# Projection stage of a hybrid decoder block: copies of token sums, weight loads and the last token sums in another place

## The chip, the cores and the metric

The kernel runs on one NeuronCore of a Trainium2 chip. The metric is the device time of one execution in microseconds; three timed runs give the time before. One more execution was taken by the hardware profiler, and all rows below come from that one. TensorE (PE) multiplies matrices and writes PSUM; VectorE (DVE), ScalarE (ACT) and GpSimd (POOL) work on elements; SyncE (SP) issues most of the DMAs. The engines run side by side and wait for one another by semaphores.

## The reference, cut to what matters

One layer over x of 1024 tokens by 1024 channels, in float32: a token mixer, a layer norm, a mixture of experts, a second layer norm. The change touches only the first product of the mixer and the forget-gate logits:

```python
z = x @ w_in          # w_in: 1024 x 4104
q, k, v, f, glu_a, glu_g, sc_b, sc_c, sc_h = jnp.split(z, IN_SPLITS, axis=-1)
br_att = fox_attention(q, k, v, f + b_forget)       # f: one logit for each of 8 heads
u = glu_a * jax.nn.sigmoid(glu_g)
...
return merged @ w_out
```

## The kernel before, in words

**Two-part numbers.** A float32 operand is split into a high part, made by ScalarE as a rounded copy, and a low part, made by VectorE or GpSimd as operand minus high part. A product is three passes on TensorE: high by high, low by high, high by low.

**Token tiles.** x is loaded by SP in eight tiles of 128 tokens (`load_x`, 512 KB each). TensorE transposes each (`transpose_in`, line 1081) into two PSUM banks; `x_bank` gives tiles 4 and 6 the banks of tile 2, and tiles 5 and 7 those of tile 3. ScalarE copies the high part out (`split_x_in`, line 1601) and VectorE subtracts the low part (line 2014).

**Whole-tile copies.** `x_sum[t]` holds tile t whole, for the first four tiles, the first half of the tokens. GpSimd adds it up for tiles 0 and 1 (`whole_x`, line 823); for tiles 2 and 3 ScalarE copies it out of PSUM (line 1648) and counts `x_kept`. The transposes of tiles 4 and 5 wait for that count, since they overwrite these banks.

**First columns, then pairs.** The first two column tiles of w_in (four weight tiles of 256 KB, `raw(0)` to `raw(3)`) are multiplied in the plain way (`in_mm`, line 1061), first for the first 512 tokens, in between the transposes, and then for the other 512. After them come the forget-gate matmuls (line 1147). All other columns are done in pairs of column tiles with seven products instead of eight for a 2 by 2 block (`pair_mm`, line 1103): rows of the block are the two halves of the input channels, columns the two halves of the tokens. For this, four sums of token blocks are made once (t_raw 0 to 3) for each of four units u, where unit u joins token tiles u and 4 + u; each is split into high and low part (`split_t`, ScalarE line 1559, VectorE line 2047) into the tile ts.

**Who makes the sums.** The first two sums of a unit read tile 4 + u in PSUM and are VectorE's (`x_sums` of VectorE, lines 2039 and 2041). The last two read only SBUF and are GpSimd's (`x_sums` of GpSimd, lines 830 and 831). GpSimd makes then the sums of weight tiles for each pair (`w_sums`, lines 839 to 851) and the low parts of the weights (line 857).

**What sets the order.** Each engine's instructions stand in the program as written; nothing is reordered. An engine that waits holds up all that is behind it. SP's DMAs go in the order of the code. TensorE's waits around the change: tile 6's transposes wait for the first two sums of unit 0 and tile 7's for those of unit 1 (their banks are read there); the second halves wait for all eight low parts of x; the forget-gate matmuls wait for `ADDS0` sums, the first two of unit 3 among them, because they write the banks of tile 7; the pair loop waits for ScalarE's sigmoid of the first columns (`first_out`) and the first weight's low part, and its second product for all of ts.

Of the kernel before, what the change touches and what calls it, by code (L numbers as in the profile page):

```python
# [84 lines left out]
SUMS0, ADDS0 = KEPT + 8, 8  # L85
# [59 lines left out]
def program(nc, x, w_in, b_forget, conv_w, conv_b, conv_ln_g, conv_ln_b, sc_w,  # L145
# [12 lines left out]
    with ctx:  # L158
# [242 lines left out]
        def tiles(b, n=2):  # L401

            return ps[:, b:b + n, :].rearrange("p a (k n) -> p (a k) n", n=P)
# [56 lines left out]

        def added(s, name):

            return ADDS0 + s * UNITS + ADDS.index(name) + 1
# [52 lines left out]
        def _(sp):  # L516

            def load_x(t):
                sp.dma_start(x_raw[:, t, :], x[0, t * P:(t + 1) * P, :]).then_inc(tile_in[t], 16)
# [108 lines left out]
            for t in range(4, TT):  # L628
                load_x(t)
            raw(2)  # L630
            raw(3)
            for lo, hi, src in ((ROW_CONVW, ROW_SCW, conv_w[0]), (ROW_SCW, ROW_CONVB, sc_w[0]), (ROW_CONVB, ROW_LNG, conv_b),
                                (ROW_LNG, ROW_LNB, conv_ln_g), (ROW_LNB, ROW_BGATE, conv_ln_b),
                                (ROW_BGATE, ROWS, b_gate[0].rearrange("n (h w) -> (n h) w", w=W))):
                sp.dma_start(rows[lo:hi, :], src).then_inc(rows_in, 16)
# [168 lines left out]
        def _(pool):  # L804
# [20 lines left out]
            def x_sums(u):  # L825
                pool.wait_ge(c_add, 2 * u + 2)
                wait_x(pool, u)
                if u >= 2:
                    pool.wait_ge(xt_l, TT + 4 * (u - 1))
                nc.gpsimd.tensor_tensor(t_raw[2][u % 2][:], t_raw[1][u % 2][:], x_sum[:, u, 0:KC], ALU.subtract).then_inc(w_sum, 1)  # L830
                nc.gpsimd.tensor_tensor(t_raw[3][u % 2][:], x_sum[:, u, KC:KT], t_raw[1][u % 2][:], ALU.subtract).then_inc(w_sum, 1)

# [46 lines left out]
            for u in range(4):  # L879
                x_sums(u)  # L880
# [173 lines left out]
        def _(pe):  # L1054
# [17 lines left out]
            def transpose_in(t):  # L1072

                if t in (4, 5):
                    pe.wait_ge(xt_l, t - 1)
                    pe.wait_ge(x_kept, t - 3)
                elif t >= 6:
                    pe.wait_ge(c_add, 2 * (t - 5))
                pe.wait_ge(tile_in[t], 16)
                for k in range(KT):  # L1080
                    last = nc.tensor.transpose(tiles(x_bank(t))[:, k, :], x_raw[:, t, k * P:(k + 1) * P], ident[:])
                last.then_inc(xt_t, 1)
# [54 lines left out]
            pe.wait_ge(c_add, 6)  # L1137
# [5 lines left out]
            pe.wait_ge(c_add, ADDS0)  # L1143
# [388 lines left out]
        def _(act):  # L1532
# [21 lines left out]
            def split_t(u, m):  # L1554
                if m < 2:
                    act.wait_ge(c_add, 2 * u + m + 1)
                else:
                    act.wait_ge(w_sum, KEPT + 2 * u + m - 1)
                nc.scalar.activation(ts[:, m, 0, :, u * P:(u + 1) * P], t_raw[m][u % 2][:], ACT.Copy).then_inc(xt_h, 1)
# [43 lines left out]
            def forget(part):  # L1603
                if part == 0:
                    act.wait_ge(f_mm, 1)
                    act.wait_ge(w_sum, SUMS0)
# [38 lines left out]
            split_w(1)  # L1645
            for t in range(KEPT, 4):
                act.wait_ge(xt_l, t + 1)
                nc.scalar.activation(x_sum[:, t], tiles(x_bank(t)), ACT.Copy).then_inc(x_kept, 1)
            split_x_in(4)
# [334 lines left out]
        def _(dve):  # L1984
# [49 lines left out]
            def x_sums(u):  # L2034
# [5 lines left out]
                dve.wait_ge(c_add, 2 * u + 1)  # L2040
                nc.vector.tensor_tensor(t_raw[1][u % 2][:], b[:, KC:KT], t_raw[0][u % 2][:], ALU.subtract).then_inc(c_add, 1)

# [76 lines left out]
            split_w(3)  # L2119
            split_x_in(7)  # L2120
            split_t(0)
            x_sums(2)
            split_t(1)
            dve.wait_ge(wf_ok, 1)
            nc.vector.tensor_tensor(wf_two[:, :, FLO:], wf_raw[:], wf_two[:, :, 0:HEADS], ALU.subtract).then_inc(wf_ok, 1)
            x_sums(3)
            split_t(2)
# [514 lines left out]
```

## Time and profile before

| what | value |
|---|---|
| median of 3 runs | 1590.52 us (1589.45 to 1592.23) |
| the profiled execution | 1588.81 us, of which the span is 1587.2 us |
| TensorE busy | 1528.9 us, 96% of the span |
| VectorE, ScalarE, GpSimd busy | 79%, 57%, 29% |
| granted TensorE clock, mean | 0.989 of full speed |
| pair loop's matmuls (line 1103) on the chain that ended last | 22% |

The time of the profiled execution is 1.6 us more than its span: what lies before the first and after the last instruction of the span. Times in the rows count from the start of the span. A line number is that of the kernel before. "Busy" counts an instruction's time on its engine; a wait is told as idle time in front of an instruction, with what ended it.

### The profile page before, as it was taken

What the parts mean: (1) busy time and instruction counts of PE and PEld (TensorE: products, weight loads), DVE (VectorE), ACT (ScalarE), POOL (GpSimd) and SP (SyncE); (2) the same over time, 40 slices, a digit from 0 to 9 for tenths busy, and PEclk for the clock granted to TensorE, in tenths of its full rate; (3) what the DMA queues carried; (4) which work ended last, traced back from release to release, by engine and by line L of the source; (5) the groups of instructions that cost most, each with busy time, mean ns of one, the idle gap of its engine ahead of it and who ended that gap; (6) DMA issues with size and microseconds to landing.
All of it is one profiled execution on the core that took longest, in us unless ns stands there. A gap on an engine that the chain in (4) does not pass through costs nothing.

```text
span 1587.2 us, 20599 instructions
## 1 busy us (share of the span) xinstructions
PE 1528.9 (96%) x7507; PEld 1275.0 (80%) x7507; DVE 1252.6 (79%) x1553; ACT 907.5 (57%) x1288; POOL 460.2 (29%) x384
## 2 busy tenths in 40 slices
PE   7999999999999999999999997999999999999991
PEld 6788888888888888888888875888888888888880
DVE  6988889785766666645855886999999999999994
ACT  5633333334565555536312335888888888888885
POOL 4988778777112211000001011111111111111122
PEclk9999999999999999999999999999999999999996
DMA  4254352645523332144734668999999999999947
GB/s 162 42 99 93 81 93 81 150 86 149 149 68 108 96 106 81 54 166 120 258 109 150 237 237 296 353 372 386 374 369 369 373 374 368 367 368 361 369 159 229
DMA packets 137537, 335.65 MB, mean 211 GB/s; under 512 B 18321, under 2 KB 87953, under 8 KB 112860
## 3 DMA queue, kind: packets, MB, share of 16 engines
q1 hardware_dynamic: 123564, 304.65, 57.2%
q0 software_dynamic: 13872, 29.68, 6.6%
q8 instruction: 60, 0.98, 0.2%
q14 instruction: 41, 0.34, 0.1%
HBM read 299.90 MB, written 51.68 MB: 222 GB/s over the span
## 4 chain that ended last, share of the span: by engine, by line
PE 90%; DVE 4%; DMA 2%; ACT 1%; issue 1%; POOL 1%; SPq 0%; ACTq 0%; DVEq 0%; POOLq 0%
PE ps L1447 33%; PE ps L1061 27%; PE ps L1103 22%; PE ps L1215 2%; PE ps L1201 2%; PE ps L1458 2%; PE ps L1466 1%; DMA w_raw<-in_w_in 1%; DVE ts L2047 0%; ACT zsq L1978 0%; DMA z_d<-ye,row_half 0%; DVE zout L2609 0%; DMA xg<-x_d,tok_tab 0%; DMA z_d<-ye_last,row_half 0%; PE ps L1192 0%
## 5 line engine op out<-in xcount | busy, mean ns | idle before, releaser
L2543 DVE TENSOR_TENSOR e_lo<-e_raw,e_hi 128x1024 fp32r<-128x1024 f32 x376 | 435.4, 1219 | 15.2 <-ACT e_hi L1886 10.4
L1886 ACT ACTIVATE e_hi<-e_raw 128x1024 fp32r<-128x1024 f32 x376 | 366.0, 1049 | 0.5 <-PE ps L1447 0.5
L1103 PE MATMUL ps<-ts,w_hi 128*128 128x512 f32 x576 | 177.3, 389 | 0.1
L1447 PE MATMUL ps<-e_hi,xe_hi 128*128 128x512 f32 x512 | 163.1, 400 | 4.1 <-DVE e_lo L2543 3.6
L1552 ACT ACTIVATE w_hi<-w_raw 128x512 fp32r<-128x512 f32 x127 | 79.8, 630 | 152.3 <-PE ps L1103 76.4
L1447 PE MATMUL ps<-e_lo,xe_hi 128*128 128x512 f32 x512 | 159.2, 392 | 0.0
L1447 PE MATMUL ps<-e_hi,xe_lo 128*128 128x512 f32 x512 | 159.2, 392 | 0.0
L2092 DVE SCALAR_TENSOR_TENSOR ps<-upad,cols,ps 128x1024 f32<-128x1024 f32 x116 | 148.9, 1284 | 4.4 <-ACT ps L1576 2.7
L1061 PE MATMUL ps<-xt_hi,w_hi 128*128 128x512 f32 x320 | 125.8, 403 | 2.7 <-ACT w_hi L1552 1.7
L1103 PEld LDWEIGHTS ps<-ts,w_hi 128*128 128x128 f32 x576 | 108.1, 188 | 22.8 <-DVE u L2069 0.5
L974 POOL DMA_INDIRECT xg<-x_d,tok_tab x32 | 33.6, 1049 | 309.1 <-PE ps L1458 291.8
L1061 PE MATMUL ps<-xt_hi,w_lo 128*128 128x512 f32 x320 | 122.1, 391 | 0.0
L1061 PE MATMUL ps<-xt_lo,w_hi 128*128 128x512 f32 x320 | 121.9, 391 | 0.0
L1447 PEld LDWEIGHTS ps<-e_hi,xe_lo 128*128 128x128 f32 x512 | 96.4, 188 | 21.3
L1447 PEld LDWEIGHTS ps<-e_lo,xe_hi 128*128 128x128 f32 x512 | 96.4, 188 | 20.9
L1103 PE MATMUL ps<-ts,w_lo 128*128 128x512 f32 x288 | 112.0, 389 | 0.0
L1447 PEld LDWEIGHTS ps<-e_hi,xe_hi 128*128 128x128 f32 x512 | 93.3, 190 | 21.1 <-issue 3.9
L1694 ACT ACTIVATE pt_hi<-ps 128x1024 fp32r<-128x1024 f32 (+3 forms) x64 | 41.7, 651 | 113.3 <-PE ps L1201 113.1
L857 POOL TENSOR_TENSOR w_lo<-w_raw,w_hi 128x512 fp32r<-128x512 f32 x65 | 86.6, 1332 | 31.2 <-ACT w_hi L1552 30.9
L2174 DVE TENSOR_REDUCE rmax<-ps 128x1 f32<-128x1024 f32 (+3 forms) x64 | 48.3, 755 | 58.7 <-PE ps L1192 58.7
L990 POOL DMA_INDIRECT z_d<-ye,tok_tab x28 | 46.7, 1667 | 160.9 <-ACT ye L1906 149.0
L1103 PE MATMUL ps<-xt_hi,w_hi 128*128 128x512 f32 x216 | 84.1, 389 | 0.2 <-POOL w_lo L857 0.2
(396 smaller groups left out, 3375.0 us busy)
## 6 DMA issues: line engine op xcount, KB each, us to landing
e_raw<-in_w_up SPq DMA_DIRECT2D x128, 1024.0 KB, 21.8
e_raw<-in_w_down SPq DMA_DIRECT2D x64, 1024.0 KB, 20.6
w_raw<-in_w_in SPq DMA_DIRECT2D x56, 256.0 KB, 4.7
w_raw<-in_w_gate SPq DMA_DIRECT2D x47, 256.0 KB, 3.3
gate_s<-gates_d SPq DMA_DIRECT2D x22, 512.0 KB, 3.7
gates_d<-gate_t POOLq DMA_DIRECT2D x16, 512.0 KB, 4.0
qkv_d<-qs SPq DMA_DIRECT2D x12, 512.0 KB, 5.5
w_raw<-in_w_branch SPq DMA_DIRECT2D x24, 256.0 KB, 4.6
```

The source lines that it names most:

```text
L857: nc.gpsimd.tensor_tensor(w_lo[:, c % RING], whole(c), w_hi[:, c % RING], ALU.subtract).then_inc(lo_pool, 1)
L974: nc.gpsimd.indirect_dma_start(out=xg[:], out_offset=None, in_=x1_d, in_offset=bass.IndirectOffsetOnAxis(ap=tok, axis=0), bounds_check=SEQ ...
L990: nc.gpsimd.indirect_dma_start(out=z_d, out_offset=bass.IndirectOffsetOnAxis(ap=row, axis=0), in_=ye[:].rearrange("p h n -> p (h n)"), in_ ...
L1061: last = nc.tensor.matmul(o(h, c1 - c0), st(k), mv(k, c0, c1), start=start and k == nk[0] and n == 0, stop=h in stop and k == nk[-1] and n ...
L1103: last = nc.tensor.matmul(ps[:, bank, :], w[:, c % RING, k, :], mv, start=k == 0 and n == 0, stop=k == KC - 1 and n == PASSES - 1)
L1447: last = nc.tensor.matmul(ps[:, banks + h, :], st[:, s, :], w[:, s0 % RSPL, h * HALF:(h + 1) * HALF], start=s == 0 and m == 0, stop=s == n ...
L1552: nc.scalar.activation(w_hi[:, c % RING], whole(c), ACT.Copy).then_inc(hi_ok, 1)
L1694: nc.scalar.activation(pt_hi[n % 2][:, 0:ntiles(r), (r % 2) * P:(r % 2 + 1) * P], tiles(4)[:, 0:ntiles(r), :], ACT.Copy).then_inc(pt_h, 1)
L1886: nc.scalar.activation(e_hi[:, (UPT + s) % RSPL, :], e_raw[r][:, s % 2, :], ACT.Copy).then_inc(e_h, 1)
L2092: link(nc.vector.scalar_tensor_tensor(flat(4), src, col(ROW_CONVW + j, i), flat(4), ALU.mult, ALU.add))
L2174: nc.vector.tensor_reduce(rmax[:, n % 2:n % 2 + 1], s_bank(n)[:, 0:ntiles(ORDER[n % TT]) * P], AX.X, ALU.max, negate=True).then_inc(max_ok, 1)
L2543: nc.vector.tensor_tensor(e_lo[:, sp_, :], e_raw[raw_slot(b, s)][:, s % 2, :], e_hi[:, sp_, :], ALU.subtract).then_inc(e_all, 1)
```

## The change: what it does

Three things in the first 50 us of the program. On ScalarE the copies of tiles 2 and 3 into x_sum stand ahead of the split of weight tile 1. On SP's queue the weight tiles 2 and 3 stand ahead of token tiles 6 and 7. The last two sums of each unit go from GpSimd to VectorE (`x_sums_2`), and one counter, `c_add`, counts all sixteen sums in VectorE's order (`T_ORDER`, `summed`).

```diff
--- before.py
+++ after.py
@@ -82,7 +82,8 @@
 KB = 1024
 PASSES = 3
 KEPT = 2
-SUMS0, ADDS0 = KEPT + 8, 8
+SUMS0, ADDS0 = KEPT, 16
+T_ORDER = [(_u, _m) for _u, _ms in ((0, (0, 1)), (1, (0, 1)), (0, (2, 3)), (1, (2, 3)), (2, (0, 1, 2, 3)), (3, (0, 1, 2, 3))) for _m in _ms]
 LN_D = 5
 ZH = HALF + 1
 POOL9 = 3
@@ -458,6 +459,10 @@
 
             return BANKS[(s * UNITS + j) % len(BANKS)]
 
+        def summed(u, m):
+
+            return T_ORDER.index((u, m)) + 1
+
         def added(s, name):
 
             return ADDS0 + s * UNITS + ADDS.index(name) + 1
@@ -625,10 +630,12 @@
                 load_x(t)
             raw(0)
             raw(1)
-            for t in range(4, TT):
-                load_x(t)
+            load_x(4)
+            load_x(5)
             raw(2)
             raw(3)
+            load_x(6)
+            load_x(7)
             for lo, hi, src in ((ROW_CONVW, ROW_SCW, conv_w[0]), (ROW_SCW, ROW_CONVB, sc_w[0]), (ROW_CONVB, ROW_LNG, conv_b),
                                 (ROW_LNG, ROW_LNB, conv_ln_g), (ROW_LNB, ROW_BGATE, conv_ln_b),
                                 (ROW_BGATE, ROWS, b_gate[0].rearrange("n (h w) -> (n h) w", w=W))):
@@ -822,14 +829,6 @@
                 pool.wait_ge(xt_l, t + 1)
                 nc.gpsimd.tensor_tensor(x_sum[:, t], xt_hi[:, :, rows_], xt_lo[:, :, rows_], ALU.add).then_inc(w_sum, 1)
 
-            def x_sums(u):
-                pool.wait_ge(c_add, 2 * u + 2)
-                wait_x(pool, u)
-                if u >= 2:
-                    pool.wait_ge(xt_l, TT + 4 * (u - 1))
-                nc.gpsimd.tensor_tensor(t_raw[2][u % 2][:], t_raw[1][u % 2][:], x_sum[:, u, 0:KC], ALU.subtract).then_inc(w_sum, 1)
-                nc.gpsimd.tensor_tensor(t_raw[3][u % 2][:], x_sum[:, u, KC:KT], t_raw[1][u % 2][:], ALU.subtract).then_inc(w_sum, 1)
-
             def w_sums(s, m):
                 if m == 1:
                     pool.wait_ge(raw_in[1], 16 * (s + 2))
@@ -876,8 +875,6 @@
 
             for t in range(KEPT):
                 whole_x(t)
-            for u in range(4):
-                x_sums(u)
             for m in (1, 2, 3):
                 w_sums(0, m)
             for c in range(FIRST, FIRST + 3):
@@ -1075,7 +1072,7 @@
                     pe.wait_ge(xt_l, t - 1)
                     pe.wait_ge(x_kept, t - 3)
                 elif t >= 6:
-                    pe.wait_ge(c_add, 2 * (t - 5))
+                    pe.wait_ge(c_add, summed(t - 6, 1))
                 pe.wait_ge(tile_in[t], 16)
                 for k in range(KT):
                     last = nc.tensor.transpose(tiles(x_bank(t))[:, k, :], x_raw[:, t, k * P:(k + 1) * P], ident[:])
@@ -1134,13 +1131,13 @@
             for c in range(FIRST):
                 in_mm(c, HALVES[1:]).then_inc(w_used, 1)
             pe.wait_ge(rows_in, 16 * 6)
-            pe.wait_ge(c_add, 6)
+            pe.wait_ge(c_add, summed(2, 1))
             for j in range(CT):
                 last = nc.tensor.transpose(ps[:, 4, j * ROWS:(j + 1) * ROWS], rows[:, j * P:(j + 1) * P], ident[0:ROWS, 0:ROWS])
             last.then_inc(cols_ok, 1)
             pe.wait_ge(wf_ok, 2)
             pe.wait_ge(consts, 9)
-            pe.wait_ge(c_add, ADDS0)
+            pe.wait_ge(c_add, summed(3, 1))
             for k in range(KT):
                 for w, v in ((FLO + HEADS, xt_hi), (HEADS, xt_lo))[::1 if k == 0 else -1]:
                     for h, c0, c1 in HALVES:
@@ -1552,10 +1549,7 @@
                 nc.scalar.activation(w_hi[:, c % RING], whole(c), ACT.Copy).then_inc(hi_ok, 1)
 
             def split_t(u, m):
-                if m < 2:
-                    act.wait_ge(c_add, 2 * u + m + 1)
-                else:
-                    act.wait_ge(w_sum, KEPT + 2 * u + m - 1)
+                act.wait_ge(c_add, summed(u, m))
                 nc.scalar.activation(ts[:, m, 0, :, u * P:(u + 1) * P], t_raw[m][u % 2][:], ACT.Copy).then_inc(xt_h, 1)
 
             def keep(s):
@@ -1603,7 +1597,7 @@
             def forget(part):
                 if part == 0:
                     act.wait_ge(f_mm, 1)
-                    act.wait_ge(w_sum, SUMS0)
+                    act.wait_ge(c_add, ADDS0)
                     nc.scalar.activation(fe[:], flat(6)[FLO:FLO + HEADS, :], ACT.Identity, bias=bf[:]).then_inc(f_act, 1)
                 elif part == 1:
                     act.wait_ge(f_mm, 2)
@@ -1642,10 +1636,10 @@
             for t in range(4):
                 split_x_in(t)
             split_w(0)
-            split_w(1)
             for t in range(KEPT, 4):
                 act.wait_ge(xt_l, t + 1)
                 nc.scalar.activation(x_sum[:, t], tiles(x_bank(t)), ACT.Copy).then_inc(x_kept, 1)
+            split_w(1)
             split_x_in(4)
             split_w(2)
             split_x_in(5)
@@ -2037,8 +2031,13 @@
                 if u >= 2:
                     dve.wait_ge(xt_l, TT + 4 * (u - 1))
                 nc.vector.tensor_tensor(t_raw[0][u % 2][:], b[:, 0:KC], x_sum[:, u, 0:KC], ALU.subtract).then_inc(c_add, 1)
-                dve.wait_ge(c_add, 2 * u + 1)
+                dve.wait_ge(c_add, summed(u, 0))
                 nc.vector.tensor_tensor(t_raw[1][u % 2][:], b[:, KC:KT], t_raw[0][u % 2][:], ALU.subtract).then_inc(c_add, 1)
+
+            def x_sums_2(u):
+                dve.wait_ge(c_add, summed(u, 1))
+                nc.vector.tensor_tensor(t_raw[2][u % 2][:], t_raw[1][u % 2][:], x_sum[:, u, 0:KC], ALU.subtract).then_inc(c_add, 1)
+                nc.vector.tensor_tensor(t_raw[3][u % 2][:], x_sum[:, u, KC:KT], t_raw[1][u % 2][:], ALU.subtract).then_inc(c_add, 1)
 
             def split_t(u):
                 for m in range(4):
@@ -2117,13 +2116,17 @@
             x_sums(1)
             split_x_in(6)
             split_w(3)
+            x_sums_2(0)
             split_x_in(7)
+            x_sums_2(1)
             split_t(0)
             x_sums(2)
+            x_sums_2(2)
             split_t(1)
             dve.wait_ge(wf_ok, 1)
             nc.vector.tensor_tensor(wf_two[:, :, FLO:], wf_raw[:], wf_two[:, :, 0:HEADS], ALU.subtract).then_inc(wf_ok, 1)
             x_sums(3)
+            x_sums_2(3)
             split_t(2)
             split_t(3)
             first_out()
```

SP's queue at the start of the program, before; x_raw are token tiles, w_raw weight tiles, rows and wf_raw small parameters.

```order
L519 DMA x_raw<-in_x 128x1024 x4
L540 DMA w_raw<-in_w_in 128x4x128 x2
L519 DMA x_raw<-in_x 128x1024 x4
L540 DMA w_raw<-in_w_in 128x4x128 x2
L635 DMA rows<-in_conv_w 31x512
```

The same place after the change.

```order
L524 DMA x_raw<-in_x 128x1024 x4
L545 DMA w_raw<-in_w_in 128x4x128 x2
L524 DMA x_raw<-in_x 128x1024 x2
L545 DMA w_raw<-in_w_in 128x4x128 x2
L524 DMA x_raw<-in_x 128x1024 x2
L642 DMA rows<-in_conv_w 31x512
```

Weight tiles 2 and 3 moved past token tiles 6 and 7; all else stands as it stood.

VectorE from the low part of tile 6 to the first sums of unit 2, before; t_raw_54, 56, 58 and 60 are the four sums of units 0 and 2, and 55, 57, 59 and 61 those of units 1 and 3.

```order
L2014 TENSOR_TENSOR xt_lo<-ps,xt_hi 128x8x128 [waits xt_h]
L2032 TENSOR_TENSOR w_lo<-w_raw,w_hi 128x512 [waits hi_ok]
L2014 TENSOR_TENSOR xt_lo<-ps,xt_hi 128x8x128 [waits xt_h]
L2047 TENSOR_TENSOR ts<-t_raw_54,ts 128x4x128 [waits xt_h]
L2047 TENSOR_TENSOR ts<-t_raw_56,ts 128x4x128 [waits xt_h]
L2047 TENSOR_TENSOR ts<-t_raw_58,ts 128x4x128 [waits xt_h]
L2047 TENSOR_TENSOR ts<-t_raw_60,ts 128x4x128 [waits xt_h]
L2039 TENSOR_TENSOR t_raw_54<-ps,x_sum 128x512 [waits xt_l,x_kept]
L2041 TENSOR_TENSOR t_raw_56<-ps,t_raw_54 128x512 [waits c_add]
```

The same place after the change.

```order
L2008 TENSOR_TENSOR xt_lo<-ps,xt_hi 128x8x128 [waits xt_h]
L2026 TENSOR_TENSOR w_lo<-w_raw,w_hi 128x512 [waits hi_ok]
L2039 TENSOR_TENSOR t_raw_58<-t_raw_56,x_sum 128x512 [waits c_add]
L2040 TENSOR_TENSOR t_raw_60<-x_sum,t_raw_56 128x512
L2008 TENSOR_TENSOR xt_lo<-ps,xt_hi 128x8x128 [waits xt_h]
L2039 TENSOR_TENSOR t_raw_59<-t_raw_57,x_sum 128x512 [waits c_add]
L2040 TENSOR_TENSOR t_raw_61<-x_sum,t_raw_57 128x512
L2046 TENSOR_TENSOR ts<-t_raw_54,ts 128x4x128 [waits xt_h]
L2046 TENSOR_TENSOR ts<-t_raw_56,ts 128x4x128 [waits xt_h]
L2046 TENSOR_TENSOR ts<-t_raw_58,ts 128x4x128 [waits xt_h]
L2046 TENSOR_TENSOR ts<-t_raw_60,ts 128x4x128 [waits xt_h]
L2033 TENSOR_TENSOR t_raw_54<-ps,x_sum 128x512 [waits xt_l,x_kept]
```

Two subtractions stand ahead of tile 7's low part and two behind it; in the same way two more follow the first sums of units 2 and 3.

## Rows read from the trace of the kernel before

**Rows 1.** Waits of TensorE, whole span: total us, times, longest.

```profile
PE ps L1103 <- POOL w_lo L857: 0.2, 1, 0.2
```

**Rows 2.** TensorE in order of time: start, us, instruction, idle before it.

```profile
9.52 1.09 PE L1081 MATMUL ps<-ident,x_raw 128*128 128x128 f32 x8 [0.30 <-DMA x_raw<-in_x]
...
16.15 1.06 PE L1081 MATMUL ps<-ident,x_raw 128*128 128x128 f32 x8 [1.73 <-ACT x_sum L1648]
...
21.61 1.03 PE L1081 MATMUL ps<-ident,x_raw 128*128 128x128 f32 x8
22.82 0.50 PE L1061 MATMUL ps<-xt_hi,w_hi 128*128 128x512 f32 x1 [0.17 <-DVE w_lo L2032]
...
27.48 0.50 PE L1061 MATMUL ps<-xt_hi,w_hi 128*128 128x512 f32 x1 [0.77 <-DVE w_lo L2032]
...
41.72 0.65 PE L1147 MATMUL ps<-xt_hi,wf_two 128*40 128x512 f32 x2
...
49.48 0.47 PE L1103 MATMUL ps<-xt_hi,w_hi 128*128 128x512 f32 x1 [0.15 <-POOL w_lo L857]
```

**Rows 3.** ScalarE in order of time.

```profile
14.51 0.63 ACT L1552 ACTIVATE w_hi<-w_raw 128x512 fp32r<-128x512 f32 x1 [2.33 <-DMA w_raw<-in_w_in]
15.05 1.92 ACT L1648 ACTIVATE x_sum<-ps 128x1024 f32<-128x1024 f32 x2
...
21.39 0.63 ACT L1552 ACTIVATE w_hi<-w_raw 128x512 fp32r<-128x512 f32 x1 [3.12 <-DMA w_raw<-in_w_in]
...
43.19 1.28 ACT L1540 ACT_TABLE_LOAD   x1
...
45.41 0.62 ACT L1552 ACTIVATE w_hi<-w_raw 128x512 fp32r<-128x512 f32 x1
```

**Rows 4.** Issues on SP, tiles 4, 5: start, us; landing; DMA shares, 0 to 30.

```profile
4.06 0.56 SPq L519
x_raw<-in_x SPq DMA_DIRECT2D x1, 512.0 KB, 11.7
4.66 0.70 SPq L519
x_raw<-in_x SPq DMA_DIRECT2D x1, 512.0 KB, 12.4
DMA  0057997799995246789999985522221111011258
```

**Rows 5.** VectorE in order of time.

```profile
15.17 0.69 DVE L2032 TENSOR_TENSOR w_lo<-w_raw,w_hi 128x512 fp32r<-128x512 f32 x1 [1.00 <-ACT w_hi L1552]
...
27.81 1.23 DVE L2014 TENSOR_TENSOR xt_lo<-ps,xt_hi 128x1024 fp32r<-128x1024 f32 x1 [0.38 <-ACT xt_hi L1601]
28.95 2.49 DVE L2047 TENSOR_TENSOR ts<-t_raw,ts 128x512 fp32r<-128x512 f32 x4
...
32.88 4.67 DVE L2047 TENSOR_TENSOR ts<-t_raw,ts 128x512 fp32r<-128x512 f32 x4
37.47 0.21 DVE L2125 TENSOR_TENSOR wf_two<-wf_raw,wf_two 128x64 fp32r<-128x64 f32 x1
...
38.38 0.69 DVE L2041 TENSOR_TENSOR t_raw<-ps,t_raw 128x512 f32<-128x512 f32 x1
38.99 12.59 DVE L2047 TENSOR_TENSOR ts<-t_raw,ts 128x512 fp32r<-128x512 f32 x8
```

**Rows 6.** GpSimd in order of time.

```profile
20.94 1.28 POOL L830 TENSOR_TENSOR t_raw<-t_raw,x_sum 128x512 f32<-128x512 f32 x1 [7.31 <-DVE t_raw L2041]
...
33.04 1.67 POOL L830 TENSOR_TENSOR t_raw<-t_raw,x_sum 128x512 f32<-128x512 f32 x1 [4.47 <-DVE t_raw L2041]
...
42.47 1.74 POOL L839 TENSOR_TENSOR w_s<-w_raw 128x512 f32<-128x512 f32 x1
```

**Rows 7.** The first pair's last weight load: its issue on SP, its landing time.

```profile
29.22 0.52 SPq L550 DMA_DIRECT2D w_raw<-in_w_in  x1
DMA to landing us min/median/max: 5.4/5.4/5.4
```

## The prediction

> **What bounds the kernel now.** I read the waits of TensorE first, over the whole span. The projection's pair loop (line 1103) has one wait in all of it, 0.2 us long, at its very start [rows 1]. From its first matmul at 49.48 us TensorE therefore runs the loop at its own pace, and a change ahead of 49.48 can only move that start: every microsecond there goes one for one to the end. Second I read TensorE in order of time from 9 to 50 us [rows 2]. The reader is to see how few holes there are: 1.73 us ahead of token tile 4's transposes (16.15), 0.17 and 0.77 us ahead of the products that need weight tiles 2 and 3 (22.82 and 27.48), and 0.15 us ahead of the pair loop. Together 2.82 us, 0.18% of the run: more than that cannot be won here. Third come ScalarE [rows 3] and the DMA landings [rows 4], which say what stands behind those holes, and last VectorE and GpSimd [rows 5, 6], which say what the moved sums cost.
>
> My sum is made on the profiled execution: 1588.81 us, of which 1587.2 us are span. The median of the three timed runs is 1.71 us above it, and the difference that I find is put on the median.
>
> **Token sums ahead of the second weight split (ScalarE).** Before, the two copies of tiles 2 and 3 (x_sum, 1.92 us for both) stand behind the split of weight tile 1, which waits 2.33 us for its DMA until 14.51; they start at 15.05 [rows 3]. The first ends near 16.1, and tile 4's transposes, which reuse tile 2's PSUM banks, start at 16.15. With the order turned round, the copies fill that wait: ScalarE is free from 14.51 - 2.33 = 12.2, each takes 0.96, and they are done by 14.1, before the weight arrives at 14.5. So the split itself loses nothing, and the copy is off the path by 3 us. But the transposes also need tile 4 itself: issued at 4.06, landed 11.7 us later, at 15.76 [rows 4]. All DMAs up to tile 5 keep their order, so this landing stays. What is late next is thus the DMA: transposes at 15.76 + 0.08 = 15.84, a gain of 0.31 of the 1.73 us. The pieces that follow (the third pass, tile 5 landing at 4.66 + 12.4 = 17.06, weight tile 1) have slack, so TensorE asks for tile 6 at 21.61 - 0.31 = 21.30.
>
> **Weight tiles 2 and 3 ahead of token tiles 6 and 7 (SP queue).** Weight tile 2 was taken up by ScalarE at 21.39 as it landed [rows 3]; token tiles come 1.3 us apart (15.76, 17.06) [rows 4], so tile 7 landed near 19.7 and a weight tile took 1.7 us. That is the lower price, 3.4 for two. The upper one is the first pair of weight tiles: token tile 3 arrived at 9.5 (the transposes at 9.52) [rows 2], weight tile 1 at 14.5: 5.0 for two, and the row of DMA shares dips there (5, 2, 4 tenths in the slices from 9.0 to 11.25 us) [rows 4]. Now tile 6 comes behind both: 17.06 + 3.4 + 1.3 = 21.8 at best, 17.06 + 5.0 + 1.3 = 23.4 at worst. I take 21.9, since all twelve transfers are the same and the last of them should land when it did. TensorE, ready at 21.30, then waits until 21.98, which is 0.37 later than before. This eats the gain of tile 4.
>
> In return the two holes for weight tiles close. Weight tile 2 lands near 18.8, is split by ScalarE and VectorE by 21.3, and is needed at 23.0. Weight tile 3 lands by 20.6; its second split is on VectorE behind tile 6: transposes end at 23.0, copy 1.0, subtraction 1.23, split 0.69 [rows 5], done by 26.0; needed at 26.9. So the products with weight tile 3 start at 27.48 + 0.37 - 0.17 - 0.77 = 26.91, 0.57 us earlier than before. The second halves keep this lead (tile 7's low part is done at 29.2, needed at 29.8), and TensorE would reach the forget-gate matmuls at 41.72 - 0.57 = 41.15.
>
> **The last sums on VectorE.** Eight subtractions of 128x512 leave GpSimd (1.28 us alone [rows 6]) and enter VectorE's queue. None stood there before; the nearest row is another subtraction of that size with both inputs in SBUF, 0.69 us alone [rows 5], in a row 0.62 (four in 2.49). A pair with its own semaphore wait I put at 1.33 us; bounds are 1.25 and, with GpSimd at work beside it, 3.1. The forget-gate matmuls use the banks of tiles 5 and 7, so they wait for the first two sums of unit 3. Before, these were done at 39.07, 2.65 us ahead of 41.72: slack. Now VectorE does, from tile 7's low part at 29.1 on: last sums of unit 1 (1.33), split of unit 0 (2.42), first sums of unit 2 (1.42), its last sums (1.33), split of unit 1 (2.42 alone), the small gate weight (0.2), first sums of unit 3 (1.42): 10.54, so 39.65, if GpSimd is quiet.
>
> It is not. Its sums are gone, so it begins the weight sums of the first pair when their last tile lands. That load went out at 29.22, 1.80 after weight tile 3's second split, and took 5.4 us [rows 7]; it now lands near 26.0 + 1.8 + 5.4 = 33.2, where before GpSimd came to it only at 42.47 [rows 6]. So three weight sums run from 33.2, beside VectorE instructions with two inputs in SBUF. What that costs is in the rows: the four splits from 28.95 took 2.49 with GpSimd idle, the four from 32.88 took 4.67 beside two GpSimd sums (from 33.04), the eight from 38.99 took 12.59 beside a row of GpSimd instructions of 1.74, some seven [rows 5, 6]. Both come to 1.09 us on VectorE for each GpSimd instruction: (4.67 - 2.49) / 2, and (12.59 - 2 x 2.49) / 7. The first weight sum falls beside first sums that read PSUM, which costs nothing; two others fall into the chain: 2.2 us (bounds one and three: 1.1 and 3.3). First sums of unit 3 are done at 41.85, the forget-gate matmuls start at 41.9: a wait of 0.75 that was not there, and 0.17 later than before.
>
> The Trainium skill, page "SBUF — State Buffer", section "Who interferes with whom", speaks against this part: a VectorE instruction with two SBUF inputs and a GpSimd instruction that reads SBUF exclude one another for the whole instruction. By that rule each GpSimd instruction would cost VectorE its full 1.28 and the sum would end 0.4 us later, at 1590.9; the trace has the conflict but at 1.09.
>
> **Up to the pair loop.** The gate matmuls take 7.6 us (41.72 to 49.33), so TensorE is at the loop at 49.5. It needs ScalarE's sigmoid and GpSimd's low part of the first weight. Unit 3's last sums end at 43.2; ScalarE's split 0.63, then table load and sigmoid as before (43.19 to 45.41, 2.2), the weight's high part 0.62, GpSimd 1.3 to 1.75 [rows 3, 6]: 48.4. In hand 1.1, and the hole of 0.15 goes. Splits of units 2 and 3 end near 50, needed at 52.3. If that cover is gone, each microsecond late costs one.
>
> **Sum.** -0.31 (tile 4), +0.68 (tile 6), -0.94 (weight tiles 2 and 3), +0.74 (forget gate waits for VectorE), -0.15 (loop start): +0.02 us, no change. Forecast 1590.5 us.
>
> **Rivals.**
> - TensorE's gains are kept: tile 6 lands by 21.2 and only one weight sum hits the chain. Then -0.31 - 0.94 - 0.15 = -1.4 and the gate's sums are done at 40.3, in time: 1589.1. For it: TensorE's pieces have no other limit. Against it: even the cheaper landing rows give 21.8.
> - Slower: tile 6 at 23.4 and three weight sums in VectorE's chain. Tile 6's lateness passes to VectorE as +1.4 (its subtraction, weight split and tile 7 follow it), so the gate's sums end at 39.65 + 1.4 + 3.3 = 44.35 and the gate matmuls start 2.6 late: 1593.1. It decides once those sums end after 41.72. For it: the first weight pair did cost 5.0 us. A still longer gap in the DMAs (3.2 us for each weight tile) would add 1.5.
> - The change does all it says: tile 4 is there earlier and every hole closes, -2.8, 1587.7. Against it is tile 4's landing at 15.76.
>
> **How the numbers follow.** Forecast 0.45, gains kept 0.25, slower rival 0.20, everything closes 0.04, something else 0.06. The two nearest rivals give 1589.1 to 1593.1; the three runs of before spread 1.1 below and 1.7 above their median, so the range is 1588.4 to 1593.6. 0.2% is 3.2 us, about what a measurement of this kernel can tell from no change. Faster by more needs more than all holes: 0.05. Slower by more needs the slower rival with the longer DMA gap or a late loop start: 0.10. Within it: 0.85.
>
> **What would show it.** In the changed profile: transposes of tile 4 near 15.8, waiting for a DMA and not for x_sum; a new wait of tile 6's transposes for its DMA until about 22; no waits for weight tiles 2 and 3; weight sums on GpSimd from about 33 instead of 42.5; a new wait ahead of the forget-gate matmuls for a VectorE sum near 41.9; the pair loop at 49.5 and none of its waits after that. I am wrong if the loop starts more than 1.5 us away from 49.5, or if the time after it changes.

## The result, and the profile after

The changed kernel took 1593.36 us (median of 20 runs, 1591.85 to 1600.38), the kernel before beside it 1590.49 us (20 runs, 1587.36 to 1594.41). The ratio is 1.0021, with a 95% interval of 1.0014 to 1.0028: slower by 3.3 us (2.2 to 4.5), where no change was forecast. The medians lie 2.9 us apart; a ratio is estimated from the single runs and can differ from the quotient of the medians by 0.1%. The time lies inside the range of the prediction, but its side was the one given a chance of 0.10. The profiled execution took 1592.91 us with a span of 1591.3 us.

TensorE's waits over the changed kernel's span (who waited, for whom: total us, times, longest us; the 10.4 holds 4.62 us at the very start, which the kernel before has too, 4.58), then TensorE in order of time (start, us, what, idle before it and what ended it). Line numbers of TensorE are three less than before.

```profile
PE ps L1078 <- DMA x_raw<-in_x: 10.4, 3, 4.9
...
PE ps L1144 <- DVE t_raw L2035: 0.6, 1, 0.6
```

```profile
15.45 1.06 PE L1078 MATMUL ps<-ident,x_raw 128*128 128x128 f32 x8 [0.87 <-DMA x_raw<-in_x]
...
20.68 0.39 PE L1058 MATMUL ps<-xt_hi,w_lo 128*128 128x512 f32 x1
26.00 1.94 PE L1078 MATMUL ps<-ident,x_raw 128*128 128x128 f32 x8 [4.93 <-DMA x_raw<-in_x]
27.59 0.78 PE L1058 MATMUL ps<-xt_hi,w_hi 128*128 128x512 f32 x1
28.17 0.63 PE L1058 MATMUL ps<-xt_lo,w_hi 128*128 128x512 f32 x1
...
31.59 1.03 PE L1078 MATMUL ps<-ident,x_raw 128*128 128x128 f32 x8
...
47.28 0.62 PE L1144 MATMUL ps<-xt_hi,wf_two 128*40 128x512 f32 x2 [0.64 <-DVE t_raw L2035]
...
54.67 0.39 PE L1100 MATMUL ps<-xt_hi,w_hi 128*128 128x512 f32 x1
```

Against [rows 2] three small holes are gone (0.17 and 0.77 for weight tiles 2 and 3, 0.15 at the pair loop), the one ahead of tile 4 has shrunk from 1.73 to 0.87, and two are new: 0.64 ahead of the forget-gate matmuls, and 4.93 ahead of token tile 6. Behind the large one the rows show a second loss: eight transposes take 1.94 us instead of 1.03, a matmul of 128x512 lasts 0.63 us (at 28.17) instead of 0.39 (at 20.68). The stretches say why (start and end, length, time busy and instructions of each engine, then TensorE's granted clock, the DMA engines' busy share, GB/s):

```profile
22.00:24.00 2.00, 0.00 (x0) 0.00 (x0) 1.97 (x3) 0.00 (x0) 0.00 (x0) 0.81 0.22 65
24.00:26.00 2.00, 0.00 (x0) 0.03 (x1) 0.14 (x1) 0.00 (x0) 0.00 (x0) 0.50 0.25 73
26.00:28.00 2.00, 2.00 (x9) 2.00 (x10) 0.00 (x0) 0.02 (x1) 0.00 (x0) 0.50 0.14 36
28.00:30.00 2.00, 2.00 (x6) 1.52 (x6) 0.96 (x1) 1.52 (x2) 0.00 (x0) 0.50 0.13 33
30.00:32.00 2.00, 2.00 (x12) 1.65 (x11) 2.00 (x4) 0.00 (x0) 0.00 (x0) 0.98 0.17 49
```

While TensorE stood idle its granted clock went from 1.00 to 0.50, that is from 2.4 to 1.2 GHz, and stayed there until about 30 us.

The 5.19 us by which the loop starts later (54.67 against 49.48) split by the starts of four instructions. The transposes of tile 6 start at 26.00 instead of 21.61: 4.39. From there to tile 7's transposes it takes 5.59 us; before it took 4.07 (to 25.68): 1.52 more. From there to the forget gate 15.69 instead of 16.04, and on to the loop 7.39 instead of 7.76: 0.72 won. 4.39 + 1.52 - 0.72 = 5.19.

Why tile 6 is late stands on SP's queue and in the landings. First the changed kernel's issues (start, us until the next can go), then, of the issues of weight tiles 2 (5.42) and 3 (6.14) and token tiles 6 (9.46) and 7 (13.13), the time to landing:

```profile
3.89 1.49 SPq L524 DMA_DIRECT2D x_raw<-in_x  x2
5.42 4.00 SPq L545 DMA_DIRECT2D w_raw<-in_w_in  x2
9.46 4.27 SPq L524 DMA_DIRECT2D x_raw<-in_x  x2
```

```profile
w_raw<-in_w_in SPq DMA_DIRECT2D x1, 256.0 KB, 14.6
...
w_raw<-in_w_in SPq DMA_DIRECT2D x1, 256.0 KB, 18.4
...
x_raw<-in_x SPq DMA_DIRECT2D x1, 512.0 KB, 16.4
...
x_raw<-in_x SPq DMA_DIRECT2D x1, 512.0 KB, 14.0
```

Landings: 20.0, 24.5, 25.9 and 27.1. Token tile 5, issued at 4.70 with 11.8 us to landing, had landed at 16.5, so the weight tiles came 3.5 and 4.5 us one behind the other. SP came to tile 6 at 9.46, 4.06 us later than before (5.40), as its two weight issues stood ahead. This is not shown to be the reason: tile 6 took another 16.4 us to land, and in a later profile it was issued at 10.81 and landed at 24.1, so 1.35 us later and 1.8 us earlier. What does go with the late landing is that the DMA engines ran half empty from 16 us on. These stretches show it, first of the kernel before, then of the changed one:

```profile
14.00:16.00 2.00, 0.42 (x2) 0.00 (x0) 0.87 (x2) 1.49 (x3) 0.00 (x0) 1.00 1.03 416
16.00:18.00 2.00, 1.85 (x13) 1.65 (x14) 0.00 (x0) 1.71 (x3) 0.00 (x0) 1.00 0.97 319
```

```profile
14.00:16.00 2.00, 1.13 (x8) 0.73 (x7) 0.91 (x2) 0.88 (x2) 0.00 (x0) 1.00 0.90 262
16.00:18.00 2.00, 2.00 (x16) 1.77 (x15) 0.39 (x1) 1.02 (x1) 0.00 (x0) 1.00 0.57 209
18.00:20.00 2.00, 2.00 (x12) 1.67 (x10) 1.97 (x3) 0.00 (x0) 0.00 (x0) 1.00 0.53 192
```

The long issues of weight tiles 2 and 3 stood in the rows of the kernel before as well, 3.88 us against 1.23 for the first two, behind everything that TensorE waits for.

```profile
2.79 1.23 SPq L540 DMA_DIRECT2D w_raw<-in_w_in  x2
...
7.11 3.88 SPq L540 DMA_DIRECT2D w_raw<-in_w_in  x2
```

### The profile page after: what moved, and what is told of

It reads as the page before. It is cut to its first block, busy times and chain, and to the rows that moved or that the text cites. A ratio compares the mean times of both kernels' runs of the same rounds, so it can differ in the third digit from the quotient of the medians.

```text
span 1591.3 us, 20595 instructions
## 1 busy us (share of the span) xinstructions
PE 1532.3 (96%) x7507; PEld 1279.5 (80%) x7507; DVE 1249.5 (79%) x1561; ACT 907.6 (57%) x1288; POOL 447.0 (28%) x376
## 4 chain that ended last, share of the span: by engine, by line
PE 91%; DVE 4%; DMA 2%; ACT 1%; issue 1%; SPq 1%; POOL 0%; ACTq 0%; DVEq 0%; POOLq 0%
PE ps L1444 33%; PE ps L1058 27%; PE ps L1100 22%; PE ps L1212 2%; PE ps L1198 2%; PE ps L1455 2%; DMA x_raw<-in_x 1%; PE ps L1463 1%; PE ps L1144 0%; ACT zsq L1972 0%; DVE ts L2046 0%; DMA z_d<-ye,row_half 0%; DVE zout L2612 0%; SPq L545 0%; DMA z_d<-ye_last,row_half 0%
```

## The experiments

Two measures are used. The start of the pair loop in the profile tells of the head alone. The ratio tells of the whole, but with 11 runs only to about 0.1%, 1.6 us: from the loop's start to the end of the span the profiles took from 1536.4 to 1543.1 us, with no relation to the change made. So the first question is how far the loop's start itself moves from one execution to another; it was answered last, and stands first here.

### The kernel before, three more profiles

No edit.

> The kernel before, unchanged, for a second profile of its head. Theory S (the landings scatter, and the first profile of before was an early one): the pair loop starts between 49.5 and 52, about 1 to 2 us later than 49.5 on the mean of the profiles, as the two profiles of copies and sums alone lie 2.6 us apart and those of the changed kernel 1.9; the waits for weight tiles 2 and 3 (0.17 and 0.77) change by that. Rival F (before's head is fixed): 49.5 within 0.3 again, and the excess of the changed kernel over it is 3.3 to 5.2, of which later stretches take 1 to 2 back.

> The kernel before, unchanged, a third profile. Theory S: the loop between 49.5 and 52. Rival F: 49.5 within 0.3.

> The kernel before, unchanged, a fourth profile. Theory S: the loop between 49.5 and 52; the mean of the four near 50.7. Rival F: 49.5 within 0.3.

The loops started at 50.06, 49.81 and 49.61. The head of the kernel before is fixed to 0.6 us, and the mean of the four starts is 49.74. Neither guess came out as put: all three starts lie in theory S's range and the first profile was the earliest of the four, but their mean is not near 50.7; rival F is nearer, though only one of the three lies clearly within its 0.3.

### The changed kernel, two more profiles

No edit.

> The changed kernel once more, to see how far tile 6's landing and the pair loop's start wander from run to run. If the landing is set by what is queued, within 1.5 us of 25.9 and a loop start within 2.5 us of 54.7; if it was a chance of the one profiled execution, tile 6 lands by 22.5 and the loop starts by 50.5.

> The changed kernel, on the same chip as the three others, as their measure. Both theories: the loop starts at 54.1 to 54.7, the hole ahead of tile 6 is 4.5 to 4.9 us, the clock falls to the lower level after it. Theory H: the median is 4.6 to 5.2 us above before (ratio 1.0031). Rival G or R: 3 us above, ratio 1.0014 to 1.0028 as first timed.

```profile
25.76 1.23 PE L1078 MATMUL ps<-ident,x_raw 128*128 128x128 f32 x8 [4.52 <-DMA x_raw<-in_x]
```

```profile
24.23 1.50 PE L1078 MATMUL ps<-ident,x_raw 128*128 128x128 f32 x8 [2.70 <-DVE t_raw L2035]
```

Tile 6 is late in all three profiles, by a hole of 4.93, 4.52 and 2.70 us, and the clock fell in all three. It landed at 25.9, 25.6 and 24.1; in the kernel before's first profile it landed at 18.4. In the last one the row names a VectorE sum that ended at 24.10, but the sum that this instruction waits for had been done at 20.6, and tile 6 (issued at 10.81, 13.3 to landing) landed at 24.11: the wait is the DMA's again. The loops started at 54.67, 54.14 and 52.75, 4.1 us behind the kernel before on the mean. Timed a second time, the changed kernel was at 1592.87 us (12 runs) against 1590.66, ratio 1.0015 (1.0006 to 1.0024). That is the figure of rivals G and R and not of theory H, which asked for 4.6 us or more; but the loop of this profile, at 52.75, was also only 3.0 us late.

### Each part alone

Only the weight loads moved:

```diff
-            for t in range(4, TT):
-                load_x(t)
+            load_x(4)
+            load_x(5)
             raw(2)
             raw(3)
+            load_x(6)
+            load_x(7)
```

> The kernel before with only the weight tiles 2 and 3 moved ahead of token tiles 6 and 7 on SP. Theory L (the loads): tile 6's transposes wait for their DMA until about 26 us, 4 to 5 us of idle TensorE, the granted clock falls to its lower level for some us behind it, and the pair loop starts 4.5 to 7 us later than the 49.48 us of before; time 0.15% to 0.4% above before. Rival V (VectorE's queue with the moved sums makes the loss): without the sums the loop starts by 51 us and the time is within 0.1% of before.

```profile
24.30 1.06 PE L1083 MATMUL ps<-ident,x_raw 128*128 128x128 f32 x8 [3.01 <-DMA x_raw<-in_x]
...
51.73 0.47 PE L1105 MATMUL ps<-xt_hi,w_hi 128*128 128x512 f32 x1 [1.19 <-POOL w_lo L859]
```

1594.11 us, ratio 1.0017 (1.0008 to 1.0026), loop at 51.73, 2.0 late. The hole ahead of tile 6 is there without the copies and without the moved sums: theory L in kind, and rival V is out. But its sizes were too large: tile 6 landed at 24.1 and not at 26, the loop was 2.0 late and not 4.5 or more, and the clock did not fall behind the hole.

Only the two copies:

```diff
-            split_w(1)
             for t in range(KEPT, 4):
                 act.wait_ge(xt_l, t + 1)
                 nc.scalar.activation(x_sum[:, t], ...)
+            split_w(1)
```

> The kernel before with only the two copies ahead of the second weight split. Both theories: tile 4's transposes start with that tile's landing, 15.3 to 15.9 us instead of 16.15; the pair loop starts at 49.1 to 49.5 us, since GpSimd's low part of the first weight was done only at 49.33 before; time within 0.1% of before. If the copies cost something, the second weight split or the second weight's products are later than 14.5 and 18.8 us.

1589.69 us, ratio 1.0001 (0.9991 to 1.0011), loop at 49.10. Tile 4's transposes started at 15.78 and waited for their DMA.

Only the sums moved to VectorE, loads and copies as before:

```diff
+            def x_sums_2(u):       # VectorE, called behind x_sums(u) or split_w(3)
...
-            for u in range(4):     # GpSimd
-                x_sums(u)
```

> The kernel before with only the last sums moved to VectorE. Theory L: the forget-gate matmuls start at 41.7 to 42.5 us, waiting at most 0.8 us for VectorE; the pair loop at 49.3 to 50.1; time within 0.1% of before. Rival V: the wait ahead of the forget-gate matmuls is 2 us or more, the loop starts at 51.5 us or later.

```profile
43.19 0.63 PE L1142 MATMUL ps<-xt_hi,wf_two 128*40 128x512 f32 x2 [1.33 <-DVE t_raw L2033]
```

1592.76 us, ratio 1.0009 (0.9998 to 1.002), loop at 50.61, 0.9 late. This lies between theory L and rival V. The forget-gate matmuls start 1.45 us later than in the four profiles of before (41.74 on the mean), and 0.58 of that is won back on the way to the loop. The ratio does not tell it from no change.

### Copies and sums, loads as before

The first diff undone in the changed kernel.

> The changed kernel with the weight tiles 2 and 3 back behind token tile 7, copies and sums as changed. Theory L: tile 6's transposes wait for no DMA, the clock stays at its upper level, the pair loop starts at 48.5 to 49.7 us, the time is within 0.1% of before. Rival V: the loop starts at 52 us or later, behind a wait of the forget-gate matmuls for a VectorE sum, and the time is 0.15% or more above before.

> The changed kernel with the loads in the order of before, again (copies and sums alone), since its profiled execution came to the pair loop 1.2 us early while its median was 2 us above the kernel before. Theory H (the head decides): the loop starts at 48.3 to 48.5 and the median is 1 us under the kernel before, ratio 0.9993, or at least not over it. Rival R (what follows the head, from the router to the experts, moves by more than the head and not with it): the loop starts at 48.3 to 48.5 again and the median is again over the kernel before, ratio 1.0005 to 1.0014.

> Copies and sums alone, a third profile. If these alone gain, the loop starts under 49.5, as at 48.3 in the first; if the first profile was an early one, between 49.5 and 51, with waits for weight tiles 2 and 3 on VectorE as in the second (1.20 and 0.60).

The loops started at 48.30, 50.89 and 49.43, mean 49.54; the ratios were 1.0014 (1.0005 to 1.0023) and 1.0005 (0.9994 to 1.0016). The first profile promised 1.2 us won, which the two others did not repeat: a lucky one. In the second, weight tile 2 came 2.2 us later (ScalarE took it up at 22.20 instead of 20.02) and TensorE waited 1.20 and 0.60 for the two weight tiles. In the head these two parts together are worth nothing that three profiles can tell, and their forget-gate wait was 0.69, 1.08 and 1.82. Neither gain nor loss of them is settled by the ratios: the first interval lies over 1, the second holds it, and no loop start explains the first. So theory H and rival R are not told apart here: a loop start that lies within 1.5 us of before's is too small a lever. The same copies and sums are in the next kernel, whose ratio is not over 1.

### One weight tile ahead instead of two

```diff
             load_x(5)
             raw(2)
-            raw(3)
             load_x(6)
             load_x(7)
+            raw(3)
```

> The changed kernel with only weight tile 2 ahead of token tiles 6 and 7, weight tile 3 behind them. Theory P: one weight tile ahead costs 3.5 to 4.5 us, tile 6 lands at 20.5 to 22.5 instead of 25.9, a hole of at most 1.5 us and no fall of the clock; pair loop at 48.5 to 50.5. Rival: the price comes with any weight tile ahead (SP's own issue is held up), tile 6 lands at 24 or later.

> The changed kernel with weight tile 2 alone ahead of tiles 6 and 7, timed. Theory H: the loop starts near 51.0 as in the first look and the median is about 1.5 us above before, ratio 1.0009. Rival R: the median doesn't follow the loop's start; it lies anywhere within 2 us of it, as of the kernel with copies and sums alone. The wait of the forget gate's matmuls for VectorE, 2.15 us in the first look, is to be seen again, as the split of weight tile 3 stands ahead of the token sums on VectorE.

```profile
21.23 1.03 PE L1078 MATMUL ps<-ident,x_raw 128*128 128x128 f32 x8
...
42.04 0.63 PE L1144 MATMUL ps<-xt_hi,wf_two 128*40 128x512 f32 x2 [2.15 <-DVE t_raw L2035]
```

Tile 6 is in time: no wait ahead of it in either profile, as it landed at 19.3 and 19.2. Weight tile 2 came only 1.1 and 1.5 us behind token tile 5, so one tile ahead costs far less than half of two. The loops started at 50.99 and 48.84; timed, 1589.59 us, ratio 0.9996 (0.9987 to 1.0005). Theory P had the hole right and the clock wrong, which fell in the first profile behind the wait at the forget gate (last section). Theory H missed: in the timed kernel's profile the loop started 2 us earlier than in the first, and the median was not above before. The wait of 2.15 did come again, as 2.13. So the loss of the changed kernel needs the second weight tile ahead of tile 6 and does not come from the order as such. This version is not told apart from the kernel before either.

SP's issues in the second profile, weight tile 2 and then token tiles 6 and 7:

```profile
5.37 0.65 SPq L545 DMA_DIRECT2D w_raw<-in_w_in  x1
6.06 4.95 SPq L524 DMA_DIRECT2D x_raw<-in_x  x2
```

Here the long issue is that of the token tiles, and they are in time. A long issue is thus not a mark of the weight loads, and does not by itself make a tile late.

### Pieces of another shape

Weight tiles 2 and 3 in the changed kernel's order come as 128 rows of 2 KB instead of 512 rows of 512 B; they are read from x, so their values are not the weights. Bytes and places in the queue are the same.

```diff
+                if c in (2, 3):
+                    sp.dma_start(w_raw[:, c]..., x[0, (c - 2) * P:(c - 1) * P, 0:KC * P])...
+                    return
                 sp.dma_start(w_raw[:, c % RING], src.rearrange("(k p) n -> p k n", p=P))...
```

> The changed kernel with weight tiles 2 and 3 read as 128 rows of 2 KB from x instead of 512 rows of 512 B from the weights: same bytes, same place in the queue, a quarter of the pieces (the values are not the weights, so what is computed differs, and only the first 60 us are compared). Theory P (many short pieces): both weight tiles and tile 6 land by 20 us, SP's issues of them take under 1 us each, no hole at tile 6, clock at its upper level. Rival B (bytes ahead in the queue): two weight tiles take 3.4 us or more and tile 6 lands at 21.5 or later.

SP's issues, then TensorE:

```profile
5.34 1.81 SPq L546 DMA_DIRECT2D w_raw<-in_x  x2
7.20 2.80 SPq L524 DMA_DIRECT2D x_raw<-in_x  x2
```

```profile
22.21 1.03 PE L1081 MATMUL ps<-ident,x_raw 128*128 128x128 f32 x8
...
41.75 0.62 PE L1147 MATMUL ps<-xt_hi,wf_two 128*40 128x512 f32 x2 [0.87 <-DVE t_raw L2038]
```

Tile 6 landed in time, at 20.7 (0.7 later than theory P asked and 2.3 later than in the first profile of before), the loop started at 49.14, and SP was held 1.81 us instead of 4.00. The bytes ahead of tile 6 are thus not what delays it in the changed kernel; the form in which they come is, as far as one profile shows. Size and number of the pieces and the tensor that they are read from changed together here, so which of these it is stays open.

### The clock by itself

Twenty matmuls whose result nobody reads, ahead of tile 6's wait in the changed kernel:

```diff
+                if t == 6:
+                    for k in range(WARM):      # 20
+                        nc.tensor.matmul(ps[:, 4, :], w_hi[:, 0, k % KC, :], xt_hi[:, k % KC, 0:HALF], ...)
                 pe.wait_ge(tile_in[t], 16)
```

> The changed kernel with 20 idle matmuls of 128x512 (results thrown away) on TensorE between the wait for the first sums of unit 0 and tile 6's wait for its DMA, some 4.6 us of work that fills the hole. Theory C (the half-speed stretch after the hole comes from the hole): the granted clock stays at its upper level from 20 to 32 us, tile 6's transposes take 1.05 us instead of 1.94 and the third weight tile's products follow at 0.23 us each, so the pair loop starts 1.4 to 2 us earlier than the 54.7 of the changed kernel, with tile 6 landing as late as there. Rival: the clock falls there for another reason, the half-speed stretch stays, loop at 54 to 55.

```profile
21.45 4.70 PE L1079 MATMUL ps<-xt_hi,w_hi 128*128 128x512 f32 x20
25.99 1.03 PE L1082 MATMUL ps<-ident,x_raw 128*128 128x128 f32 x8
...
29.60 1.04 PE L1082 MATMUL ps<-ident,x_raw 128*128 128x128 f32 x8
...
45.48 0.64 PE L1148 MATMUL ps<-xt_hi,wf_two 128*40 128x512 f32 x2 [0.83 <-DVE t_raw L2039]
```

Tile 6's transposes start at the same 25.99, but here because the twenty matmuls end then: tile 6 itself had landed at 22.4, not as late as expected (its issue at 9.39 and the time to landing):

```profile
x_raw<-in_x SPq DMA_DIRECT2D x1, 512.0 KB, 13.0
```

So the twenty matmuls themselves held TensorE up, and the one thing to compare is what follows the same start. The clock stays at 1.00, tile 7's transposes follow after 3.61 us instead of 5.59, and the forget gate starts 1.80 us earlier (45.48 against 47.28), the loop 1.76 earlier (52.91). That is the price of the fallen clock. Weight tiles 2 and 3 came 1.6 and 2.5 us one behind the other in this execution, so the price of the same order of loads moves by several us from one execution to another. The one time of this kernel, 1597.12 us, was not lower: behind the loop's start its profile took 1542.5 us against 1536.6, in the scatter named above.

### Does a delay of the head reach the end?

The same twenty matmuls in the kernel before.

> The kernel before, with 20 matmuls of 128x512 whose result nobody reads issued ahead of token tile 6's transposes: a delay of the head alone, with TensorE busy, so that no transfer, no wait and no clock changes by intent. They took 4.70 us in the changed kernel. Theory H (a delay of the head is carried to the end): the pair loop starts near 54.2, and the median is about 4.7 us, ratio 1.003, above the kernel before. Rival G (later work takes part of a delay back, as the profile of the changed kernel seems to show at the entry to the experts): the pair loop starts at 54.2 and the median is only 2 to 3.5 us above, ratio 1.0013 to 1.0022. If VectorE, ScalarE and GpSimd use the delay to get ahead, the loop starts less than 4.7 late (the 0.77 wait for a weight tile and the 0.15 at the loop go): 53.3.

The loop started at 52.95, 3.2 us late on the mean of before, as part of the 4.70 is taken up by waits that close; a wait of 1.21 for GpSimd stood at the loop. The median was 1595.70 us, ratio 1.0032 (1.0021 to 1.0043), that is 5.0 us (3.3 to 6.8). That is theory H: a delay of the head arrives at the end, and the interval's lower end, 3.3, is about what the head had lost. Why the median shows 1.8 us more than the one profile's head is not known. Rival G, by which later work takes part of it back, has no support in this run.

## Why the prediction was wrong, step by step

**The loop bounds, and a change ahead of it goes to the end:** held. The pair loop has no wait behind its start in the changed kernel either, and the delayed kernel before shows that the head's loss arrives. Loop starts of 4.1 us more on the mean stand against 2.2 and 2.9 us of the two medians; the intervals reach to 3.8 and 4.5. Whether the rest is scatter or the later stretches really take a microsecond back stays open. The prediction's list of holes from 9 us on was not whole: one more, as large as the largest, stands ahead of the first products. The change leaves it as it is (1.76 in the changed kernel), so the sum does not suffer, but 2.82 us was not all that stood there.

```profile
12.33 1.17 PE L1061 MATMUL ps<-xt_hi,w_hi 128*128 128x512 f32 x4 [1.72 <-ACT w_hi L1552]
```

**Tile 4, -0.31:** the step held in kind. The transposes wait for the DMA and not for x_sum, at 15.45 to 15.89 in three profiles where 15.84 was forecast.

**Tile 6, +0.68: this is the step that failed.** "I take 21.9, since all twelve transfers are the same and the last of them should land when it did." Tile 6 landed at 25.9, and TensorE waited 4.93 us for it (4.52 and 2.70 in the other two profiles) where the sum had 0.68. The last of the twelve, tile 7, landed at 27.1; before, the last was weight tile 3 at 23.2 (issued at 8.46, 14.7 to landing). So the twelve did not take the same time in the other order. The range, 1.7 and 2.5 us for a weight tile, came from one profile of the old order. In five profiles with the new one (three of the changed kernel, the loads alone, the twenty matmuls) weight tile 2 came 1.6 to 3.6 us behind its forerunner and weight tile 3 came 2.5 to 4.5; only the last of the five, with tile 6 at 22.4, lies in the prediction's 21.8 to 23.4. The upper price was half of the 5.0 us of the first pair, but in that pair the second tile alone had taken 3.2 (11.3 to 14.5). The prediction named this gap in the slower rival and left it out of its 21.8 to 23.4. The form of the term was wrong too: a price for each tile, taken twice. One weight tile ahead cost 1.1 and 1.5 us, two cost 4.1 to 8.0, and two in rows of 2 KB 1.3. Why two together leave the DMA engines half empty stays open.

**What follows a long idle time: missing.** The sum had no term for TensorE's clock. From tile 6's transposes to tile 7's it took 5.59, 5.26 and 5.25 us with the fallen clock, 3.61 with the idle time filled and 3.65 with the loads alone, where the clock stayed up: 1.6 to 2.0 us, of which 1.80 arrived at the forget gate.

**Weight tiles 2 and 3, -0.94:** their holes are closed, as forecast. But this is a gain only beside a tile 6 that is in time; here weight tile 2 was split while TensorE waited for tile 6, and weight tile 3 behind that tile.

**Sums on VectorE, forget gate +0.74:** 0.64 in the changed kernel, 0.82 and 0.64 in its other profiles, and 0.69 to 2.15 where tile 6 is in time: so the term met the changed kernel's by luck, as it was worked out for a tile 6 at 22 us, and was low for most of the others. GpSimd's weight sums began at 37.3, not at 33.2, because the load of their last weight tile goes out behind VectorE's split of weight tile 3, which stands behind tile 6; with one tile ahead they began at 33.42 and 34.05. What they cost VectorE, in the changed kernel (GpSimd first, then VectorE):

```profile
40.77 1.28 POOL L846 TENSOR_TENSOR w_raw<-w_raw 128x512 f32<-128x512 f32 x1
```

```profile
41.22 1.39 DVE L2039 TENSOR_TENSOR t_raw<-t_raw,x_sum 128x512 f32<-128x512 f32 x1
42.53 0.68 DVE L2040 TENSOR_TENSOR t_raw<-x_sum,t_raw 128x512 f32<-128x512 f32 x1
```

The first sum starts beside the GpSimd instruction and takes 0.71 us more than the one behind it, which runs alone. The Trainium skill, page "SBUF — State Buffer", section "Who interferes with whom", has the two exclude one another; the trace agrees in that the VectorE sum lasts until 0.56 us behind GpSimd's end at 42.05, about one sum's own 0.68.

**Loop start, -0.15:** this hole is gone, as forecast.

**Chances.** The slower rival came out in its first half: tile 6 late and everything behind it. Its price was right by accident: it had tile 6 at 23.4 and not at 25.9, and the 1593.1 held a chain of VectorE that did not come and no clock.

## What to carry to other kernels

Before a load is moved ahead of another on the same queue, read how full the DMA engines run while loads of that form pass, in several profiles, and not only its bytes: here 512 KB in rows of 512 B in front of a tile made TensorE wait 2.7 to 4.9 us for it in the changed kernel's three profiles, and 256 KB in such rows, or the same 512 KB in rows of 2 KB, not at all. A price for one load, read off one profile, did not add up to the price of two. A hole on the engine that bounds the kernel can have a second price, the clock behind it (here 1.6 to 2.0 us), and a range should hold it. Where single executions scatter by more than the effect, compare the start of the one stretch that the change touches, over several profiles of both kernels.

## What the runs showed of the hardware

The clock did not follow the length of the idle time alone. It fell behind holes of 4.93, 4.52 and 2.70 us (changed kernel) and behind one of 2.15 us (one weight tile ahead, first profile); it did not fall behind 3.01 us (loads alone) nor behind 2.13 us (one weight tile ahead, second profile). In the first profile of the changed kernel it fell while TensorE was idle; in the second it was still 1.00 from 24 to 26 us and 0.63 from 26 to 28, so it fell when work had begun again at 25.76. What decides it is not shown here. The first profile with one weight tile ahead, behind its wait of 2.15 us at the forget gate:

```profile
42.00:44.00 2.00, 1.96 (x7) 0.88 (x8) 2.00 (x4) 1.89 (x4) 0.00 (x0) 0.75 0.00 0
44.00:46.00 2.00, 2.00 (x6) 0.70 (x5) 2.00 (x4) 1.99 (x2) 0.00 (x0) 0.50 0.00 0
46.00:48.00 2.00, 2.00 (x10) 0.82 (x9) 2.00 (x5) 2.00 (x5) 1.18 (x1) 0.90 0.00 0
```

The forget gate's matmuls then took 8.95 us to the loop, where the second profile took 7.39: 1.56 us, most of the difference between the two loop starts.

The rate of the DMA engines from 16 to 18 us depended on what stood ahead of token tile 6. It was 209 GB/s with two weight tiles in rows of 512 B, at a busy share of 0.57, and 319 to 351 GB/s in the kernel before, with one such tile and with two in rows of 2 KB. These are the stretches of the last two:

```profile
16.00:18.00 2.00, 2.00 (x16) 1.78 (x15) 0.08 (x1) 1.03 (x1) 0.00 (x0) 1.00 0.88 320
```

```profile
16.00:18.00 2.00, 1.26 (x10) 1.25 (x11) 0.69 (x1) 0.16 (x1) 0.00 (x0) 1.00 0.95 351
```

Short rows as such are not slow here, since the kernel before moved its 319 GB/s at a share of 0.97 with 595 of 684 pieces under 2 KB:

```profile
DMA packets 684, 0.64 MB, mean 319 GB/s; under 512 B 60, under 2 KB 595, under 8 KB 684
```

The Trainium skill, page "DMA: Bandwidth & Descriptors", section "Specifications", gives 512 B as the least transfer for line rate. The changed kernel's 209 GB/s do not speak against it, as the DMA engines were idle for much of that stretch; over its busy share it is 367 GB/s, an estimate (209 / 0.57), and in the kernel before 329 (319 / 0.97).
